# A decoder step with a mixer and a mixture of experts: tile norm after its residual, early staging of weights, and a later turn of a block's rows

## The diff under test

In the mixer's tail the u_b blocks run one ahead of the y_b blocks, in another order of the two accumulators. `merged` is split into new tiles `mt`/`ms`, tile by tile, and w_o is loaded into the space that `merged` leaves, row block by row block, without the three-buffer rotation. For each tile the norm follows its residual; the turn of tile t-2 stands in the middle of the product of tile t, its logits behind it. The shared expert's gate/up weights and its first two blocks of rows are loaded after tile 4. In the expert loop, `turn(u, c + 1)` goes from the head of a step to between the gate/up product and the down product, and `split_x` on both engines from the head of a step to behind `sigmoid`/`swiglu`. Some tiles change places in memory, and the accumulators change roles.

```diff
+        SEQ = [("u", 0), ("u", 1)]
+        for j in range(KD - 2):
+            SEQ += [("g", j), ("u", j + 2)]
+        SEQ += [("g", KD - 2), ("g", KD - 1)]
...
+        stage = [merged[:, k, 0:D] for k in range(KD - 1)] + [wr.rearrange("p k s -> p (k s)")]
...
+                if t == 4:
+                    sp.wait_ge(y_done, 4)
+                    shared_rows(0)
+                    group_gu(0)
+                    shared_rows(1)
...
-            for t in range(2, NTT):
-                pe.wait_ge(y_used, t - 1)
-                out_rows(t, range(KD))
-                logits(t - 2)
-                turn_h2(t - 1)
+            HALF = KD // 2
+            for t in range(NT):
...
+                out_rows(t, range(HALF))
...
+                if t >= 2:
+                    turn_h2(t - 2)
+                out_rows(t, range(HALF, KD))
+                if t >= 2:
+                    logits(t - 2)
...
             def step(u, c, w, w_next):
-                turn(u, c + 1)
                 gate_up_begin(1 - u, c + u, w_next)
                 turn_h(u, c)
-                gate_up_end(1 - u, w_next)
+                gate_up_end(1 - u, c + u, w_next)
+                turn(u, c + 1)
                 down(u, c, w)
...
@@ ScalarE, the loop of pairs
                 for u in range(2):
-                    split_x(u, i + 1)
                     split_h(u, i)
                     if_first(act, w[u + 1], part_gu)
                     sigmoid(1 - u, i + u)
+                    split_x(u, i + 1)
                     if_first(act, w[u], part_d)
                     expert_out(u, i, None if first and u == 0 else 0)
...
@@ VectorE
-            for t in range(2, NTT):
-                residual(t)
-                normed(t - 1)
+            for t in range(NT):
+                residual(t)
+                normed(t)
...
                     for u in range(2):
-                        split_x(u, i + 1)
                         split_h(u, i)
                         if_first(dve, w[u + 1], part_gu)
                         swiglu(1 - u, i + u)
+                        split_x(u, i + 1)
                         if_first(dve, w[u], part_d)
```

More of the change, by code:

```diff
@@ L1102, in late_stages @@
         xe = [[late.tile(f"xe{i}{x}", BX + 12 * D + (2 * i + j) * D, [KD, B_], F32R) for j, x in enumerate("hl")] for i in range(2)]
+        hT = [[late.tile(f"hTe{i}{x}", BX + 16 * D + (2 * i + j) * FE, [2, B_], F32R) for j, x in enumerate("hl")] for i in range(2)]
         wd = [late.tile("wdh", WS, [2, 2, D], F32R), dense.tile("wdl", 4 * T, [2, 2, D], F32R)]
         ys = [late.tile(f"ys{i}", WS + 4 * D + i * D, [D]) for i in range(2)]
[L1105 to L1108, removed]
+        g.fw, g.g2p = dense.tile("fw", 0, [D]), dense.tile("g2p", T, [D])
         def two(name):
@@ L1122, in late_stages @@
         bx_used = sem("bx_used")
-        wo_in = [sem(f"wo_in{i}") for i in range(3)]
+        wo_in = [sem(f"wo_in{i}") for i in range(KD)]
         wo_hi, wo_lo = sem("wo_hi"), sem("wo_lo")
@@ L1172, in if_first, with xe_of, tiles_of, hbank @@
                     part(p, w >> 2)
+        def xe_of(u, c):
+            return xe0 if type(c) is int and u == 0 and c == 0 else xe[u]
+        def tiles_of(ap):
+            return [ap[:, 0:TP].rearrange("p (t s) -> p t s", s=P), ap[:, TP:T]]
+        def hbank(t):
+            return [g.side[0][:], g.side[1][:]] if t < NT else [yps[:, 0, :], yps[:, 1, :]]
         def ypart(t):
-            return g.acc[(t + 1) % 2][0:tok(t)[1], 0:2, :].rearrange("p a c -> p (a c)")
+            return g.acc[t % 2][0:tok(t)[1], 0:2, :].rearrange("p a c -> p (a c)")
         @blk.sync
@@ L1192, in _, with later @@
                 weights(1, j + 1, w_oc, j * P + P)
-            weights(0, KD, w_in, C_UB)
-            weights(1, KD, w_og, 0)
+            def later(n):
+                m, p = at[SEQ[n]]
+                kind, j = SEQ[n]
+                weights(p, m, w_in if kind == "u" else w_og, j * P + (C_UB if kind == "u" else 0))
+            later(0)
+            later(1)
             sp.wait_ge(lout, 32)
@@ L1199, in _ @@
                 sp.dma_start(xb[k % 2], g.og_d[k]).then_inc(xb_in[k % 2], 16)
-            with sp.Fori(0, KD - 1) as j:
-                weights(0, j + (KD + 1), w_in, j * P + (C_UB + P))
-                weights(1, j + (KD + 1), w_og, j * P + P)
+            for n in range(2, 2 * KD):
+                later(n)
             sp.wait_ge(w_lo[1], 2 * KD + 1)
[L1205 to L1209, removed]
+            sp.dma_start(stage[KD - 1], w_o[:, KD - 1, :]).then_inc(wo_in[KD - 1], 16)
+            for k in range(KD - 1):
+                sp.wait_ge(x_lo, 2 * KD + k + 1)
+                sp.dma_start(stage[k], w_o[:, k, :]).then_inc(wo_in[k], 16)
             def tokens(t):
@@ L1214, in tokens, with mod_rows @@
                 sp.dma_start(xt[t % 2][0:n, :], src).then_inc(xt_in[t % 2], 16)
-            sp.wait_ge(x_lo, 3 * KD)
+            sp.wait_ge(wo_lo, 1)
             tokens(0)
[L1218 to L1222, removed]
+            sp.wait_ge(prod[0], 2 * KD + 1)
+            def mod_rows(q, rows):
                 sp.dma_start(rows[:, 0, :], g.mod_d[0:1, q, :].to_broadcast([P, D])).then_inc(bc_in[q], 16)
                 sp.dma_start(rows[0:TS, 1, :], g.mod_d[1:1 + TS, q, :]).then_inc(bc_in[q], 16)
+            mod_rows(0, g1b)
+            sp.wait_ge(wo_lo, 5)
+            tokens(1)
+            sp.wait_ge(prod[1], 2 * KD + 1)
+            mod_rows(1, amp2b)
+            sp.wait_ge(wo_lo, KD)
+            sp.wait_ge(merged_done, 2 * KD + 1)
+            mod_rows(2, sh2b)
             def keep_x1(t):
@@ L1234, in keep_h2, with shared_rows, group_gu, group_d @@
                 sp.dma_start(g.h2_d[s:s + n, :], h2[t % 2][0:n, :]).then_inc(h2_out[t % 2], 16)
+            def shared_rows(b):
+                u, c = b % 2, b // 2
+                s, n = tok(b)
+                if c:
+                    sp.wait_ge(x_mm[u], c + 1)
+                sp.wait_ge(h2_out[u], 16 * (c + 1))
+                sp.dma_start(xgs[u][0:n, :], g.h2_d[s:s + n, :]).then_inc(xs_in[u], 16)
+            def group_gu(i):
+                names = ("ws_gate", "ws_up") if i == 0 else ("we_gate", "we_up")
+                if i >= 2:
+                    sp.wait_ge(gu_lo, (i - 1) * NPT)
+                for x in range(2):
+                    w = a[names[x]][0] if i == 0 else a[names[x]][0][i - 1]
+                    dst = raw0 if i == 0 else raw[i % 2]
+                    sp.dma_start(dst[:, x].rearrange("p k f -> p (k f)"), w.rearrange("(p k) f -> p (k f)", p=P)).then_inc(raw_in[i % 2], 16)
+            def group_d(i):
+                if i >= 2:
+                    sp.wait_ge(d_lo, i - 1)
+                w = a["ws_down"][0] if i == 0 else a["we_down"][0][i - 1]
+                sp.dma_start(rawd[i % 2], w.rearrange("(k p) f -> p k f", p=P)).then_inc(rawd_in[i % 2], 16)
+            def group(i):
+                group_gu(i)
+                group_d(i)
             for t in range(NT):
@@ L1397, in _ @@
                 block(1, j, bx, 0)
[L1398 to L1402, removed]
+            for n, x in enumerate(SEQ):
+                m, p = at[x]
+                if x[0] == "u":
+                    block(p, m, hx, None)
+                else:
+                    block(p, m, bx, 1, bx_used if n == 2 * KD - 1 else None)
             pe.wait_ge(bx_used, KD)
@@ L1473, in turn @@
                     pe.wait_ge(xs_in[u], c * 16 + 16)
+                    rows = xgs[u]
                 else:
                     pe.wait_ge(x_in[u], c * 16 - (48 if u else 64))
+                    rows = xg[u]
                 pe.wait_ge(xlo[1 - u], c + (u + 1))
@@ L1478, in turn @@
                 for k in range(KD):
-                    mm = nc.tensor.transpose(out[:, k, :], xg[u][:, k * P:(k + 1) * P], g.ident[:])
+                    mm = nc.tensor.transpose(out[:, k, :], rows[:, k * P:(k + 1) * P], g.ident[:])
                 mm.then_inc(x_mm[u], 1)
@@ L1521, in step @@
             def step(u, c, w, w_next):
-                turn(u, c + 1)
                 gate_up_begin(1 - u, c + u, w_next)
                 turn_h(u, c)
-                gate_up_end(1 - u, w_next)
+                gate_up_end(1 - u, c + u, w_next)
+                turn(u, c + 1)
                 down(u, c, w)
+            pe.wait_ge(y_used, NT - 1)
+            out_rows(NT, range(HALF))
+            turn_h2(NT - 2)
+            out_rows(NT, range(HALF, KD - 2))
             pe.wait_ge(y_used, NT)
             turn(0, 0)
+            out_rows(NT, range(KD - 2, KD))
+            logits(NT - 2)
+            turn_h2(NT - 1)
             turn(1, 0)
+            pe.wait_ge(hT_ready, 2 * NT)
+            gate_up_begin(0, 0, 0)
+            gate_up_end(0, 0, 0)
             logits(NT - 1)
+            rank(2)
+            pe.wait_ge(y_used, NTT)
             turn_h2(NT)
-            rank(2)
+            gate_up_begin(1, 0, 0)
+            logits(NT)
+            gate_up_end(1, 0, 0)
+            turn(0, 1)
```

(167 more changed lines are left out.)

144 lines of the change are left out of this document (68 added, 76 removed).

## The program it belongs to

```python
# end of the mixer, for every token
merged = sigmoid(u_a) * y_a + sigmoid(u_b) * y_b      # u_b = h @ w_in[:, UB], y_b = o @ w_out_gla
x = x + g1 * (merged @ w_o)
h = rmsnorm(x, norm2_w) * (1 + sc2) + sh2

# 64 routed experts of width 256 (8 per token) and one shared, in blocks of 128 token rows
scores = sigmoid(h @ router_w)                        # then group-limited top 8
def run(tok, e):
    xb = h[tok]
    return (silu(xb @ we_gate[e]) * (xb @ we_up[e])) @ we_down[e]
x = x + g2 * (routed + (silu(h @ ws_gate) * (h @ ws_up)) @ ws_down)
```

## Baseline

| what | value |
|---|---|
| three runs | 2922.25 us median (2903.19 to 2930.61) |
| profiled execution, its own time / its span | 2902.72 us / 2901.1 us |
| busy share of the span | PE 87%, DVE 44%, ACT 35%, POOL 15% |
| 1540 to 1660 us (tiles of w_o and the norm) | PE 92.98 of 120 us, granted clock 0.83 to 0.84 |
| 1660 to 1780 us (last tile, first shared blocks) | PE 93.00 of 120 us, granted clock 0.54 to 0.93 |
| 1900 to 2700 us (expert loop) | PE 742.32 of 800 us, granted clock 0.97 to 0.99, DMA share 0.85 to 0.95 |

### One profiled run, no edit

One profiled execution on the slowest core, in us unless ns is written; L12 is line 12 of the kernel. 1 busy time (PEld: TensorE's weight loads), 2 busy tenths in 40 slices (PEclk: granted clock), 3 DMA queues, 4 the chain that ended last, 5 costly groups with the idle time before them and its releaser, 6 DMA issues. The chain is left out here.

```text
span 2901.1 us, 39828 instructions
## 1 busy us (share of the span) xinstructions
PE 2510.7 (87%) x13074; PEld 2149.9 (74%) x13075; DVE 1290.7 (44%) x1661; ACT 1007.1 (35%) x1125; POOL 421.9 (15%) x326
## 2 busy tenths in 40 slices
PE   8829989999989959999987879989998889899970
PEld 3319879879879848999976657877877767788760
DVE  1222333233242232122235474765676766655644
ACT  1212012021121103221122222755666665555632
POOL 0010000000000000000000252323333333233320
PEclk9959989989989979999998779999999999999995
DMA  7422022022022123132242262988998989888856
GB/s 278 133 60 66 21 67 63 22 70 59 22 70 59 22 61 112 44 82 62 45 115 80 77 211 81 319 277 255 284 325 288 347 303 297 255 260 228 289 136 203
DMA packets 194255, 438.66 MB, mean 151 GB/s; under 512 B 17449, under 2 KB 122154, under 8 KB 177465
## 3 DMA queue, kind: packets, MB, share of 16 engines
q1 hardware_dynamic: 157338, 326.43, 33.3%
q0 software_dynamic: 34368, 102.10, 14.7%
q10 hardware_dynamic: 2464, 8.91, 0.9%
HBM read 367.43 MB, written 85.16 MB: 156 GB/s over the span
## 5 line engine op out<-in xcount | busy, mean ns | idle before, releaser
L1994 DVE TENSOR_TENSOR wgul<-raw,wguh 128x1536 fp32r<-128x1536 f32 (+1 forms) x195 | 300.6, 1577 | 41.4 <-ACT wguh L1666 38.7
L1336 POOL DMA_INDIRECT acc_d<-ys,idx x97 | 186.7, 1924 | 607.1 <-DMA acc_d<-ys,idx 429.2
L1666 ACT ACTIVATE wguh<-raw 128x1536 fp32r<-128x1536 f32 (+1 forms) x195 | 247.9, 1338 | 27.1 <-DMA raw<-we_up 23.1
L1484 PE MATMUL side<-wguh,xe1l 128*128 (+1 forms) x424 | 181.1, 427 | 13.3 <-issue 13.3
L1484 PE MATMUL side<-wguh,xe0l 128*128 (+1 forms) x424 | 177.6, 419 | 3.7 <-DVE wgul L1994 3.7
L689 PE MATMUL acc<-h_hi,wi0hi 128*128 128x384 f32 (+1 forms) x480 | 175.2, 365 | 0.0
L1479 PE MATMUL acc<-ident,xg 128*128 128x128 f32 x848 | 117.7, 284 | 64.8 <-DMA xg<-h_d,idx 52.6
L1486 PE MATMUL side<-wguh,xe1h 128*128 (+1 forms) x424 | 171.0, 403 | 0.0
L1485 PE MATMUL side<-wgul,xe1h 128*128 (+1 forms) x424 | 170.6, 402 | 0.0
L1486 PE MATMUL side<-wguh,xe0h 128*128 (+1 forms) x424 | 168.9, 398 | 0.0
L1485 PE MATMUL side<-wgul,xe0h 128*128 (+1 forms) x424 | 168.1, 396 | 0.0
(11 more groups left out here) (355 smaller groups left out, 5683.7 us busy)
## 6 DMA issues: line engine op xcount, KB each, us to landing
raw<-we_gate SPq DMA_DIRECT2D x64, 1024.0 KB, 8.9
raw<-we_up SPq DMA_DIRECT2D x64, 1024.0 KB, 12.3
rawd<-we_down SPq DMA_DIRECT2D x64, 1024.0 KB, 8.5
win<-w_in SPq DMA_DIRECT2D x50, 512.0 KB, 8.3
slab<-w_ada SPq DMA_DIRECT2D x16, 1536.0 KB, 7.0
wr<-w_in SPq DMA_DIRECT2D x16, 512.0 KB, 7.0
yc_d<-hT POOLq DMA_DIRECT2D x4, 1088.0 KB, 5.7
og_d<-ogT POOLq DMA_DIRECT2D x4, 1088.0 KB, 4.4
```

The costliest lines, as they stand in the source:

```text
L1336: pool.indirect_dma_start(out=g.acc_d, out_offset=bass.IndirectOffsetOnAxis(ap=g.idx[:, b:b + 1], axis=0), in_=ys[u], in_offset=None, comp ...
L1484: M(out, x[1], w[0], start=first, stop=False)
L1666: A(wgu[0][:, p, :, lo:hi, :], raw[p][:, :, lo:hi, :], ACT.Copy).then_inc(gu_hi, 1)
L1994: V.tensor_tensor(wgu[1][:, p, :, lo:hi, :], raw[p][:, :, lo:hi, :], wgu[0][:, p, :, lo:hi, :].bitcast(F32), ALU.subtract).then_inc(gu_lo, 1)
```

## A guess before measuring

The prediction took TensorE to bound the kernel nearly everywhere. Its terms, 48 + 8 + 15 - 15 = 56 us less than 2922, gave 2866 us, 8 times in 10 between 2825 and 2908.

## Timing with the edit

Faster: a run takes 0.53% less time than it did.

| | before | after |
|---|---|---|
| median (20 runs each) | 2917.50 us | 2902.18 us |
| ratio after / before | | 0.9947, 95% interval 0.9930 to 0.9964 |
| profiled execution, its own time / its span | 2902.72 / 2901.1 us | 2899.52 / 2897.8 us |

The account below looks back on a forecast made before the run.

Parts of the forecast that it names:

- the waits for normed rows and for the last piece of `merged`: Tiles of w_o: nearly all of 40 us waiting for normed rows and two thirds of 12 us for `merged` go, 48 us.
- The clock's term: Tiles of w_o: with fewer gaps the granted clock, 0.83 to 0.84 before, rises; 8 us allowed.
- The passage's term: Change to the shared expert, 1660 to 1780 us: early rows and weights take out some 15 of 27 us.
- 15 us are lost: Expert loop: at most 45 us uncovered over 64 experts, part of it replacing waits for rows, so 15 us lost.
- the 0.7 us per expert: Expert loop, where a new expert's weights are split on VectorE: some 0.7 us per expert uncovered, at most 45 us.

## Afterwards

### Why the sum ahead of the loop came near and the total was wrong

**Measured outcome and its cause.** The kernel went from 2917.5 to 2902.2 us, ratio 0.9947 (0.9930 to 0.9964): 15 us, where 56 us were forecast. Two things moved against each other. The rearranged mixer tail, tile norm and early loads bring the last shared block 77 us forward (its output starts at 1745.1 instead of 1821.7 us). The later turn and split of a block's rows make the expert loop 71 us longer in the two traces (1000.3 to 1071.6 us). With turn and split alone put back to the head of the step, and all else as changed, the kernel took 2853.2 us: their later place costs 49 us of the whole time, and without it the change would have given 66 us (2919.4 us beside it, ratio 0.9787).

**Ahead of the loop: the sum came near, two of its three terms did not.** The forecast took 48 us from the waits for normed rows and for the last piece of `merged`, 8 us from the clock, 15 us from the passage to the shared expert, 71 us in all; 76.6 us were measured. The waits were read rightly: the one ahead of the first product with w_o went from 12.4 to 0.3 us, and in the nine tiles TensorE stood still for 34.7 us before the change and for none after it, 46.8 us together. The clock's term was too small: in the tiles TensorE was busy for 118.7 us instead of 140.3 with nearly as many instructions, so 21.6 us, not 8, came from products that run faster, at a granted clock of 1.00 instead of 0.83. The passage's term failed: from the last product with w_o to the last shared output TensorE stands still for 26.2 us, where it stood still for 27.0, and the whole stretch is 6.9 us shorter, not 15. That one term was 14 us too small and the other 8 us too large is luck. The 13.4 us by which the first product starts earlier are uncertain by up to 9 us: in the traces of eight kernels with the same work up to there, the first addition of a residual starts at 1500.9 us (the changed kernel) to 1509.8 us, and why is not explained. Which part of the 13.4 us is the new order of the blocks and which the early loading of w_o was not tried.

**The loop: the mechanism was right, its size was the error.** The prediction said that behind the turn only the down product (2.7 us) covers the split of the rows (2.6 us), that a new expert's weight subtraction ahead of it uncovers about 0.7 us, 45 us at most, and that part of this replaces waits for gathered rows, so that 15 us are lost. The waits for gathered rows did go (52.6 to 1.1 us). But TensorE waited 104.5 us for split rows, in 57 steps, 1.8 us each on average and up to 5.4 us. The net loss of the loop was 71 us in the traces, and 57 to 59 us between kernels that differ only in the place of turn and split.

The step that failed is the 0.7 us per expert, for which the prediction shows no working. Where the weight subtraction comes early it is not far off: in 40 of the 57 steps the subtraction has ended before the down product has, and the waits come to 42.5 us, 1.1 us each. What the prediction left out are the steps in which the subtraction comes late: the other 17 waits take 62.0 us. In one of them ScalarE has to wait 3.09 us for a free output buffer and so copies the high part of the weights late; VectorE is busy with the subtraction until 1.7 us after the down product has ended; swiglu and the split of the rows follow in the same queue for another 2.0 us; TensorE resumes after 4.07 us. With turn and split at the head of a step no wait for split rows is left in the loop. Leaving seven eighths of the columns out of that subtraction shows what it costs: 50.6 us of the loop with the late split, but 12.8 us with the early one, so 38 us of the loss hang on the subtraction that stands ahead of the split in VectorE's queue. In the trace after the change ScalarE and VectorE start the loop's instructions in program order throughout (1860 to 2760 us). The Trainium skill ("TensorE: Matmul & The Clock Gate", "Architectural detail: the array is 16× 32×32, not 1× 128×128") calls both queues strict FIFO. The trace agrees.

**A second term was missed: the products themselves take longer.** Of the 71 us only 40.2 are more standing still; TensorE is busy 31.1 us longer with the same work (917.2 to 948.3 us), and 27.2 us longer than with turn and split at the head (921.2 us). Part of this is the clock. After the 4.07 us pause the granted clock is 0.50, the 1.2 GHz level. The stretch of the pause, the one behind it, and a later one:

```profile
2203.00:2207.00 4.00, 0.00 (x1) 0.01 (x1) 3.97 (x5) 2.53 (x2) 0.00 (x0) 0.92 1.00 335
2207.00:2213.00 6.00, 6.00 (x15) 4.73 (x16) 3.41 (x3) 3.73 (x4) 3.34 (x2) 0.50 0.81 292
2213.20:2220.00 6.80, 6.79 (x34) 5.40 (x33) 5.73 (x6) 4.49 (x4) 1.03 (x1) 1.00 1.04 325
```

Behind the pause the 512-column products start 0.43 us apart, and 0.23 us once the clock is back at 1.00. The Trainium skill ("TensorE: Matmul & The Clock Gate", "Wait — 56ns, not 53.3ns?") gives 426.7 ns from start to start for such a product at the lower clock. The 0.43 us agree. Products over 0.55 us long number 140 in the changed loop and 84 in the one before, so by an estimate 56 x 0.2 us, about 11 us, go to products at the lower clock. Where the other 20 us of the longer busy time lie is not shown.

**The rival that fell.** Gathers and scatters looked guilty: after the change ScalarE waited 87.8 us for a free output buffer (34.8 before), and in ten of the 17 late steps such a wait stands ahead of the weights. Letting gather and scatter alternate on GpSimd took that wait to zero and 41.7 us off the loop with the late turn; 80.1 us of waits for split rows stayed. With the early turn the same edit took 40.4 us off. It is a reserve of the kernel, not a cost of this change.

**Left open.** With the short subtraction the late turn still costs 21 us of the loop; the waits for split rows (55.6 us against 65.3 us for gathered rows with the early turn) do not tell where. The loop is 58.7 us shorter with the early turn, the whole execution in the same two traces only 45.2 us (2899.5 to 2854.3), because there the shared blocks end 13.1 us later (1758.2 against 1745.1 us). Of these, 8.5 us are there at the first addition of a residual already (1509.4 against 1500.9 us), up to which the two kernels have the same order of work, and are not explained; the other 4.6 us the late turn gains in the shared blocks. Loop times are those of one profiled execution each. The traced loop before the change, 1000.3 us, belongs to an execution 15 us under its median, so 71 us is likely somewhat too large a loss; 58 us is the better figure.

### What to carry to other kernels

Before an operation is moved closer to its consumer, walk the queue of every engine that stands between the two: what counts is not how long the conversion takes but what is ahead of it in program order, and how late that can be. Waits for data that vanish after such a move are only half of the account; look for the wait that took their place, and for products that take longer behind it. An edit that wins in the changed kernel says nothing of the change until it has also been tried with the change undone: here one such edit was worth 41.7 and 40.4 us, another 50.6 and 12.8.

### What was not expected of the hardware

The order in which GpSimd issues indirect transfers was worth 40 us of a loop of 1,000 us, with the same transfers: gather 0, scatter 0, gather 1, scatter 1 instead of both gathers first. Why is not shown in full: with the early turn TensorE's waits for gathered rows fell from 59.3 to 25.3 us, with the late turn ScalarE's wait for a free output buffer from 87.8 us to zero. In the changed kernel an adding scatter of 128 x 1024 float32 took 9.4 us from the issue to its landing (the median; 6.0 to 13.5), nearly a step's length (some 11 us). The program makes each scatter wait for the one before it:

```profile
L1373 POOL DMA_INDIRECT acc_d<-ys,idx x97: 1550/1605/3617, 1758.8 to 2832.3; - x97
...
DMA to landing us min/median/max: 6.0/9.4/13.5
```
